# Sparse attention loop: the convolution's piece moved ahead of the values products

## What was changed

The call of `beside(i)`, which issues the convolution's piece of the turn, moves from behind the values products to ahead of them. The same instructions are issued, with the same waits; only their order on TensorE's queue differs. The last convolution step falls in turn 32, and the sum of squares of the convolution's output, in turn 34, moves with the piece. The memory attention uses the same function without `beside` and is unchanged.

```diff
--- before.py
+++ after.py
@@ -772,6 +772,8 @@
                     if i < len(units):
                         o = open_pair((name, i), frees, "logits", times)
                         mark(logits(o, units[i]), (name, i))
+                    if beside:
+                        beside(i)
                     n = i - ULAG - 1
                     if n >= 0:
                         key = (name + "_out", units[n][1])
@@ -780,8 +782,6 @@
                         pe.wait_ge(sem(name + "_probsT"), n + 1)
                         ins = values(ps[:, bank_of[key], :], units[n], probsT[name][n % len(probsT[name])])
                         mark(ins, key, (name + "V", n))
-                    if beside:
-                        beside(i)
                     n = i - ULAG
                     if 0 <= n < len(units):
                         kind, T, _, nt, w = units[n]
```

## What the kernel has to compute

```python
def hybrid_mixer_2(h, w_in, w_out, gn_nsa, gn_conv, conv_w, rel_bias, pe, ck1, ck2, cv1, cv2):
    proj = h @ w_in
    q, kc, vc, ks, vs, kw, vw, gl, cb, cc, cx = jnp.split(proj, IN_SPLITS, axis=-1)
    gates = jax.nn.sigmoid(gl.astype(jnp.float32)).reshape(B, S, G, HPG, 3)
    o_nsa = nsa_attention(...)         # for each branch: softmax(q k^T + bias) v, times its gate
    u = cc * cx
    u_pad = jnp.pad(u, ((0, 0), (CONV_K - 1, 0), (0, 0)))
    y = sum(conv_w[k] * u_pad[:, CONV_K - 1 - k: CONV_K - 1 - k + S] for k in range(CONV_K))
    o_conv = cb * y
    merged = jnp.concatenate([rmsnorm(o_nsa, gn_nsa), rmsnorm(o_conv, gn_conv)], axis=-1)
    return merged @ w_out
```

## Baseline

| | |
|---|---|
| median of 3 runs | 1802.42 us (1796.14 to 1807.62) |
| profiled execution, its own time | 1804.68 us |
| its span | 1802.9 us |
| mean granted TensorE clock | 0.957 of full speed |
| TensorE busy | 1651.5 us (92%) |
| VectorE busy | 930.6 us (52%) |
| ScalarE busy | 496.3 us (28%) |
| GpSimd busy | 1003.3 us (56%) |

### Profiler output for the unedited kernel

How to read it: one execution, slowest core, us unless ns; L and a number is a source line. 1 busy time by engine, 2 the same in 40 slices (tenths; PEclk the granted TensorE clock), 3 DMA queues, 4 the chain that set the end, 5 groups by cost and what they waited for, 6 DMA issues and landing times. The chain is left out here.

```text
span 1802.9 us, 20831 instructions
## 1 busy us (share of the span) xinstructions
PE 1651.5 (92%) x7798; PEld 1301.4 (72%) x7798; DVE 930.6 (52%) x1438; ACT 496.3 (28%) x952; POOL 1003.3 (56%) x945
## 2 busy tenths in 40 slices
PE   4999999998899789989998989999798799999998
PEld 2778888776677567778776777666575578888886
DVE  7684656695943452234446824776455533133135
ACT  2211431224232211124444512433444421010012
POOL 2757765574536256748880555131374177677774
PEclk9999999998999889999999999999898899999999
DMA  9354413232121043234543542001121022322221
GB/s 360 139 208 187 169 71 119 93 105 71 70 72 69 1 180 112 97 138 163 187 151 143 221 128 87 31 24 48 47 94 70 24 77 93 116 98 97 93 94 47
DMA packets 32839, 198.08 MB, mean 110 GB/s; under 512 B 3751, under 2 KB 7607, under 8 KB 11108
## 3 DMA queue, kind: packets, MB, share of 16 engines
q1 hardware_dynamic: 26184, 180.10, 27.4%
q10 hardware_dynamic: 5836, 14.03, 2.3%
q0 software_dynamic: 720, 2.62, 0.4%
HBM read 191.43 MB, written 7.66 MB: 110 GB/s over the span
## 5 line engine op out<-in xcount | busy, mean ns | idle before, releaser
L2636 POOL TENSOR_TENSOR b_wlo<-b_raw,b_whi 128x512 fp32r<-128x512 f32 x516 | 698.0, 1359 | 71.2 <-ACT b_whi L1593 35.7
L2630 POOL TENSOR_SCALAR b_whi<-b_raw 128x512 fp32r<-128x512 f32 x420 | 310.5, 739 | 706.1 <-PE ps L449 579.3
L447 PE MATMUL ps<-b_hhi,b_whi 128*128 128x512 f32 (+1 forms) x1112 | 448.5, 403 | 25.4 <-POOL b_wlo L2636 9.1
L448 PE MATMUL ps<-b_hlo,b_whi 128*128 128x512 f32 (+1 forms) x1112 | 438.9, 395 | 0.0
L449 PE MATMUL ps<-b_hhi,b_wlo 128*128 128x512 f32 (+1 forms) x1112 | 438.8, 395 | 0.0
L447 PEld LDWEIGHTS ps<-b_hhi,b_whi 128*128 128x128 f32 x1112 | 213.3, 192 | 88.2 <-issue 37.0
L449 PEld LDWEIGHTS ps<-b_hhi,b_wlo 128*128 128x128 f32 x1112 | 213.1, 192 | 45.4
L448 PEld LDWEIGHTS ps<-b_hlo,b_whi 128*128 128x128 f32 x1112 | 213.7, 192 | 43.6 <-issue 1.2
L447 PE MATMUL ps<-b_whi,b_hhi 128*128 128x512 f32 (+1 forms) x304 | 117.4, 386 | 15.0 <-DVE b_hlo L1814 5.1
L447 PE MATMUL ps<-b_ahi,b_whi 128*128 128x512 f32 x256 | 109.5, 428 | 15.7 <-ACT b_arena L1339 9.5
L449 PE MATMUL ps<-b_whi,b_hlo 128*128 128x512 f32 (+1 forms) x304 | 115.6, 380 | 0.0
(11 more groups left out here) (353 smaller groups left out, 2241.0 us busy)
## 6 DMA issues: line engine op xcount, KB each, us to landing
b_raw<-in_stream SPq DMA_DIRECT2D x165, 1024.0 KB, 4.8
bias_near<-bias_vectors ACTq DMA_DIRECT2D x1, 2298.0 KB
b_x<-in_xT SPq DMA_DIRECT2D x1, 2048.0 KB, 13.1
b_x<-in_xT ACTq DMA_DIRECT2D x1, 2048.0 KB, 7.7
h_tokens<-b_y ACTq DMA_DIRECT2D x1, 2048.0 KB, 11.8
b_arena<-in_cw ACTq DMA_DIRECT2D x1, 2048.0 KB, 7.3
out<-b_arena SPq DMA_DIRECT2D x8, 256.0 KB, 2.0
bias_compressed<-bias_vectors ACTq DMA_DIRECT2D x1, 1024.0 KB
```

The source lines that it names most:

```text
L447: pe.matmul(o, ahi_, bhi_, start=start, stop=False)
L448: pe.matmul(o, ahi_, blo_, start=False, stop=False)
L2630: nc.gpsimd.tensor_scalar(whi[:, s, c], raw[:, r, c], 1.0, 1.0, ALU.mult, ALU.mult)\
L2636: nc.gpsimd.tensor_tensor(wlo[:, s, c], raw[:, r, c], whi[:, s, c].bitcast(F32), ALU.subtract)\
```

## Forecast, written ahead of the run

The prediction took TensorE to bound most of the sparse attention's loop, about 1121 to 1275 us. Its terms, 9 + 5 - 3 = 11 us less, gave 1791 us, range 1781 to 1800.

## On the chip

About level: a run takes 0.29% less time than it did.

The kernel after takes 1798.72 us (median of 20 runs, 1794.99 to 1804.79) where the kernel before takes 1804.3 us (20 runs, 1796.14 to 1809.52): a ratio of 0.9971, 95% interval 0.9962 to 0.9980, so 5.2 us less. The forecast was 1791, 11 us less, in a range that ended at 1800. The direction held and the size was off by a factor of two.

A forecast was written before the change was run, and what follows sets the result against it.

The forecast's parts named there:

- The 9 us from the wait for ScalarE's copy: Sparse attention's loop: convolution steps ahead of the values products hide the copy, 0.4 us in some 23 turns, 9 us saved.
- The 5 us from the wait for the bank in which a query tile's outputs gather: First values product of each later tile: the piece covers most of a 6.0 us wait in 3 turns, 5 us saved.
- The 3 us lost to the convolution's single bank: Next convolution tile's first step waits some tenths for VectorE's read in most of nine wide-tile turns, about 3 us lost.
- The sum: Whole kernel: 9 + 5 - 3 = 11 us less, so 1791 us expected.
- The way to slower: Turns after a finished convolution tile wait over 2 us for the bank; time near 1806; slower by over 1% given 0.03.

## Looking back

### Why the prediction was right in its direction and wrong in its size

The change moved the convolution's steps ahead of an older unit's values products, so that ScalarE's copy of the turned probabilities could end beneath them. The kernel went from 1804.3 to 1798.7 us. The main cause of that gain is in three turns of the loop alone, those with the first values product of a later query tile: they fell from 23.97 to 14.05 us. With the new order in these three turns only, the kernel took 1795.1 where before took 1804.0; with it in all other turns only, it took 1808.7. The other turns together lost 3.4 us between the two traces.

Point by point:

- **The 9 us from the wait for ScalarE's copy, as some 23 turns at 0.4 us each.** This is the step that failed. Twenty ordinary turns (those that neither begin a convolution tile nor have a query tile's first values product) gained 1.9 us in all, 0.1 us each. The forecast took the middle between 0.11 us, the gap behind the logits' listed end, and 0.73 us, the idle time of the weight port. The true start-to-start distance from logits to the values was 1.03 us, and with nothing to wait for the next group still starts only 0.85 us after the logits, so the wait was worth 0.18. The trace before had the size in its list of waits: 8.9 us for this copy in ten turns, of which 6.6 in the last three, where no convolution step is left, and so 2.3 us in seven others. And the new order costs 0.15: convolution steps and transposes, both with 128x128 weights, used to be neighbours, the weights of the second loading beneath the first; now the values with 128x64 weights stand between them, and a turn has four changes of weight shape for three. At equal widths a turn gains 0.03 us. Where the copy is wider than the logits it gains 0.24 to 0.28 (seven turns), and where the logits are the wider ones it loses 0.12 to 0.15 (two turns).
- The Trainium skill, TensorEngine Tiling (Array Packing), section Key Properties, says that "Changing tiling mode (not just tile) drains the TensorE". The trace shows weight shapes and not modes; if a change between 128x128 and 128x64 weights counts as one, it agrees: the transposes' weight load, of the shape ahead of it, starts beneath the last convolution step, and the loads of another shape in the same turns start after 0.17 to 0.55 us of idle weight port.
- **The 5 us from the wait for the bank in which a query tile's outputs gather, in the three turns with a later tile's first values product.** The wait was right, the size too small: 9.9 us. Its listed waits were 6.0 us, 2.0 in each of three turns, and all of it went. Beyond it, in two of these turns the granted clock had fallen from 2.4 to 1.2 GHz behind the idle stretch (means 0.80 and 0.64 of full speed) and now stayed at 1.00. Against the third turn, whose clock had not fallen, I estimate that at about 4 us more. The forecast had no term for the clock.
- **The 3 us lost to the convolution's single bank.** Right in mechanism, too small: the six turns that begin a new convolution tile grew by 3.6 us, and turn 3, which begins one too and has the first tile's first values product, by 1.2. TensorE's waits for VectorE's read of the bank rose from 1.5 to 6.3 us; most were tenths of a us, as forecast, but two were 1.97 and 1.87. Turn 3 was not in the sum: VectorE frees the bank at about 1118.2 us in both traces, and before, the values product was done while TensorE waited. These rows show it, for the kernel after,

```profile
1115.44 0.92 PE L1106 MATMUL ps<-b_arena 64*128 64x384 f32 x4
1118.33 0.79 PE L447 MATMUL ps<-b_hhi,b_whi 128*128 128x512 f32 x1 [1.97 <-DVE b_arena L2425]
...
1122.18 1.07 PE L1114 MATMUL ps<-b_y,b_small 31*64 31x512 f32 x4
```

 and for the kernel before:

```profile
1116.56 1.07 PE L1114 MATMUL ps<-b_y,b_small 31*64 31x512 f32 x4 [0.35 <-ACT b_y L1339]
1118.17 0.53 PE L447 MATMUL ps<-b_hhi,b_whi 128*128 128x512 f32 x1 [0.54 <-DVE b_arena L2425]
```

- **The sum.** Forecast 9 + 5 - 3 = 11 us. In the traces 1.9 + 9.9 - 3.6 - 1.2 - 0.5 = 6.5 us, the 0.5 in the turn with the convolution's sum of squares; the medians differ by 5.6. That the sign came out right was in part luck: without the 4 us that the clock gave back, and which the forecast did not have, these terms leave 2.3 us.
- **The way to slower, VectorE as the pacer with the values idle behind the bank's wait.** It happened in single turns only, up to 2.0 us each, and did not decide the sign. That the bank waits had eaten a real gain of the ordinary turns was tested: with the old order kept wherever a new convolution tile begins, those turns took 30.5 us again (30.6 before) and the kernel 1792.3, but the 20 ordinary turns took 82.68 us there and 82.65 with the full change.
- **The order itself.** That TensorE's own order, and not the other engines, made the ordinary turns no shorter was tested with the piece behind the transposes. The copy then has the piece and the next logits to end beneath, and shapes change three times. A three-step turn of the second tile took 4.54 us for 4.74 after the change and 4.76 before it, and the kernel 1786.1 us. How much of that is due to the shape alone was not run by itself.

### What to carry to other kernels

Price a wait by start-to-start distances on the engine, against a turn in which the same pair of groups waits for nothing; the idle time of the weight port, 0.73 us here, was four times what the wait was worth, as 0.54 us of it stayed where nothing was waited for. When independent matmuls are to fill a wait, put them beside a group with the same weight shape, and look at what frees their bank: the filler that comes first in a turn also waits first. Long rare waits are worth more than their length, because the clock can fall behind them: three waits of 2.0 us were worth 9.9 us in these traces, and the short ones of twenty turns only 1.9.

### What the runs showed of the hardware

A stand of about 2 us was followed by a stretch at 1.2 GHz in some turns and not in others, with the same wait: before in turns 12 and 21 (means 0.80, 0.64) but not 30 (1.00); in the kernel with the three turns left as they were, in turns 21 and 30 (0.79, 0.77) but not 12 (1.00). A stand of about 2 us is not needed: in turn 3 of the kernel before TensorE stood for 0.35 and 0.54 us, and the granted clock was 0.57 from 1118 to 1122. In turn 34 a stand of 1.85 us came with a clock of 0.80 in the kernel after, and one of 1.84 us with 1.00 where the old order was kept at new convolution tiles. The Trainium skill, TensorE: Matmul & The Clock Gate, section What's actually happening, describes two states of 1.2 and 2.4 GHz set by recent activity; the convolution steps of a low stretch stand 0.43 us apart and those of a full one 0.23, which agrees.

A change of weight shape between neighbouring groups showed at each such boundary read: 0.32 us from a 128x128 step to the 128x64 values where the spacing of steps is 0.23, and 0.80 us for six transposes in front of logits with 64x128 weights, where it is 0.63 in front of a convolution step in the kernel with the piece behind the transposes. Within one kernel the difference is smaller: where the compressed branch's 128x128 group (L1098) comes behind six transposes, they take 0.71 us for 0.80 in the kernel after, and 0.65 for 0.75 before.
